# Squares of the two GLA halves kept in f32 and added by VectorE before one product with ones

**Profile.** How to read it: one execution, slowest core, us unless ns; L and a number is a source line. 1 busy time by engine, 2 the same in 40 slices (tenths; PEclk the granted TensorE clock), 3 DMA queues, 4 the chain that set the end, 5 groups by cost and what they waited for, 6 DMA issues and landing times.

```text
span 849.6 us, 18293 instructions; the slowest of 8 cores (844.0 to 849.6 us)
## 1 busy us (share of the span) xinstructions
PE 795.0 (94%) x5716; PEld 474.9 (56%) x5716; DVE 482.5 (57%) x916; ACT 429.9 (51%) x734; POOL 419.3 (49%) x430
## 2 busy tenths in 40 slices
PE   3888999999999999999999999989999999999991
PEld 0546656657566657656657656645555555554440
DVE  2445667667577667677767677632221122214998
ACT  1546567567577567567557567343111111114674
POOL 5233676583776683766673666561211221111554
PEclk9999999999999999999999999999999999999996
DMA  8937475534544534435721235852517221011773
GB/s 116 161 71 118 59 159 113 134 80 107 106 125 113 130 83 106 113 95 114 165 71 58 89 94 112 158 159 76 100 19 131 50 50 51 1 51 50 246 231 149
DMA packets 52860, 89.49 MB, mean 105 GB/s; under 512 B 30192, under 2 KB 35328, under 8 KB 51616
## 3 DMA queue, kind: packets, MB, share of 16 engines
q1 hardware_dynamic: 41872, 58.88, 24.5%
q0 software_dynamic: 10896, 29.45, 21.8%
HBM read 85.18 MB, written 26.28 MB: 131 GB/s over the span
## 4 chain that ended last, share of the span: by engine, by line
PE 80%; DVE 5%; issue 5%; ACT 4%; DMA 4%; POOL 1%; DVEq 0%; ACTq 0%; SPq 0%; POOLq 0%
PE PS L705 31%; PE PS L878 25%; PE PS L718 11%; PE PS L940 2%; DMA wu<-wp 2%; DVE xtp L1465 2%; PE PS L770 2%; PE PS L773 1%; PE PS L731 1%; ACT scr L1189 1%; PE PS L806 1%; DVE vbf L1334 1%; DMA S<-s 1%; ACT xn L1202 1%; PE PS L808 1%
## 5 line engine op out<-in xcount | busy, mean ns | idle before, releaser
L705 PE MATMUL PS<-xT,wu 128*128 128x512 bf16 x944 | 221.3, 381 | 4.4 <-DMA wu<-wp 3.2
L705 PEld LDWEIGHTS PS<-xT,wu 128*128 128x128 bf16 x944 | 89.0, 98 | 96.5 <-issue 7.4
L461 POOL TENSOR_TENSOR mT<-m,thb 128x413 bf16<-128x413 f32 (+1 forms) x40 | 42.2, 1056 | 161.2 <-DVE thb L1432 161.2
L878 PE MATMUL PS<-xT,wu 128*128 128x413 bf16 (+1 forms) x640 | 118.9, 338 | 0.6 <-DVE so L1396 0.6
L878 PE MATMUL PS<-onT,wu 128*128 128x413 bf16 (+1 forms) x640 | 118.8, 338 | 0.0
L533 POOL CAST S0b<-S 128x1024 bf16<-128x1024 f32 x32 | 42.1, 1315 | 126.0 <-DVE S L1388 66.1
L1426 DVE SCALAR_TENSOR_TENSOR m<-tha,PS 128x413 f32<-128x413 bf16 (+1 forms) x40 | 23.4, 585 | 135.8 <-PE PS L878 130.8
L718 PE MATMUL PS<-wu,xT 128*128 128x256 bf16 x768 | 89.4, 272 | 6.1 <-DVE vbf L1334 3.7
L878 PEld LDWEIGHTS PS<-xT,wu 128*128 128x128 bf16 x640 | 62.2, 98 | 49.8 <-issue 0.8
L878 PEld LDWEIGHTS PS<-onT,wu 128*128 128x128 bf16 x640 | 62.2, 98 | 48.8
L1157 ACT ACTIVATE tha<-PS 128x413 bf16<-128x413 f32 (+1 forms) x40 | 20.7, 517 | 134.6 <-PE PS L878 134.5
(11 more groups left out here) (157 smaller groups left out, 1273.4 us busy)
## 6 DMA issues: line engine op xcount, KB each, us to landing
S<-s SPq DMA_DIRECT2D x32, 512.0 KB, 6.3
s<-S SPq DMA_DIRECT2D x32, 512.0 KB, 4.0
wu<-wp POOLq DMA_DIRECT2D x20, 512.0 KB, 9.8
wu<-fw POOLq DMA_DIRECT2D x8, 1024.0 KB, 9.7
xtp<-xtok SPq DMA_DIRECT2D x16, 512.0 KB, 5.1
y<-xn SPq DMA_DIRECT2D x16, 512.0 KB, 3.6
onT<-wp POOLq DMA_DIRECT2D x7, 512.0 KB, 14.7
xT<-xb POOLq DMA_DIRECT2D x3, 1024.0 KB, 13.4
```

What stands on the lines that cost most here:

```text
L461: e.tensor_tensor(mT[:, dc, t0:t0 + n], m1[k % 2][:, 0:n], thb[k % 2][:, 0:n], op=ALU.add).then_inc(mt_pool.s, mt_pool.up(k))
L705: mm = e.matmul(bank[:], lhsT=wslot(st.p, piece)[:, col:col + 128], rhs=xT[:, c, X0 + st.t0:X0 + st.t0 + BLK], start=(c == 0), stop=(c == 7))
L878: mm = e.matmul(bank[:, 0:n], lhsT=wu[:, 2 * (dc % 3) + q // 2, w0:w0 + 128], rhs=rhs, start=(c == 0), stop=(c == 7))
```

**Starting point.**

- time, median of 3 runs: 850.43 us (849.95 to 850.66)
- profiled execution, its own time: 851.51 us
- its span on the slowest core (core 1): 849.6 us
- spans of the 8 cores: 844.0 to 849.6 us
- PE busy: 795.0 us, 94%
- DVE busy: 482.5 us, 57%
- ACT busy: 429.9 us, 51%
- POOL busy: 419.3 us, 49%
- chain that ended last: PE 80%, DVE 5%, issue 5%, ACT 4%, DMA 4%
- granted TensorE clock: 0.983 to 0.991 by core

**Reference program.**

```python
def _head_rmsnorm(o, g):
    o = o * lax.rsqrt(jnp.mean(o * o, axis=-1, keepdims=True) + NORM_EPS)
    return o * g.astype(jnp.float32)

o_a, s_gla_new = _chunk_gated_linear(q, k, v, log_alpha, s_gla)      # (B, T, 4, 256)
o_a = _head_rmsnorm(o_a, gla_norm_g).reshape(B, T, GLA_V).astype(x.dtype) * jax.nn.silu(gr)
...
o_b, s_hgrn_new = _chunk_gated_linear(qh, kh, ih, log_f, s_hgrn)     # (B, T, 8, 128)
o_b = _head_rmsnorm(o_b, hgrn_norm_g).reshape(B, T, HGRN_V).astype(x.dtype) * jax.nn.silu(hr)
```

**Change tried.** ScalarE writes the squares of the two GLA halves as f32 into `rst`, which is free at that time, where it wrote them as bf16 into `sqr[1]`. VectorE adds the two, right behind the `dve_og` of the second half, and writes the sum as bf16 to `sqr[1][:, 0]`. TensorE makes one product with ones of that sum in place of two accumulated products. ScalarE's logarithm waits for the sum before it overwrites `rst`, and the squares wait until GpSimd has read `rst` of the block before.

```diff
-    sqr = [sb.alloc(f"sqr{x}", [128, 2, 512], BF16) for x in range(2)]
+    sqr = [sb.alloc(f"sqr{x}", [128, 2 - x, 512], BF16) for x in range(2)]
@@ pe_ssq
-        e.wait_ge(sq_act.s, sq_act.at(p.i, 3 if h == 2 else h))
+        if h == 2:
+            e.wait_ge(sum_dve.s, sum_dve.at(p.i))
+        else:
+            e.wait_ge(sq_act.s, sq_act.at(p.i, h))
         bank = pe_bank(e, ("ssq", p.i, h), rstd_act, p.i, "ln", h)
         if h == 2:
-            e.matmul(bank[:], lhsT=ones_h[:], rhs=sqr[1][:, 0, :], start=True, stop=False)
-            mm = e.matmul(bank[:], lhsT=ones_h[:], rhs=sqr[1][:, 1, :], start=False, stop=True)
+            mm = e.matmul(bank[:], lhsT=ones_h[:], rhs=sqr[1][:, 0, :], start=True, stop=True)
@@ act_square
-        if p.i > 0:
-            e.wait_ge(ssq_done.s, ssq_done.at(p.i - 1, o if o < 2 else 2))
-        e.activation(out=sqr[o // 2][:, o % 2, :], in_=PS[:, RING + o % 2, :], func=AF.Square).then_inc(
+        if p.i > 0 and o < 2:
+            e.wait_ge(ssq_done.s, ssq_done.at(p.i - 1, o))
+        elif p.i > 0:
+            e.wait_ge(on_pool.s, on_pool.at(p.i - 1, 3))
+        out = sqr[0][:, o, :] if o < 2 else rst[3 - o][:, 0, :]
+        e.activation(out=out, in_=PS[:, RING + o % 2, :], func=AF.Square).then_inc(
             sq_act.s, sq_act.up(p.i, o))
@@ act_rstd_ln
+        if h == 0:
+            e.wait_ge(sum_dve.s, sum_dve.at(p.i))
@@ dve_step (and the same at k == 0 of dve_merge)
             dve_og(e, p, 3)
+            dve_sum(e, p)
         if gr is not None:
             dve_update(e, i - 2, 0)
@@ new function
+    def dve_sum(e, p):
+        e.wait_ge(sq_act.s, sq_act.at(p.i, 3))
+        if p.i > 0:
+            e.wait_ge(ssq_done.s, ssq_done.at(p.i - 1, 2))
+        e.tensor_tensor(sqr[1][:, 0, :], rst[1][:, 0, :], rst[0][:, 0, :], op=ALU.add).then_inc(
+            sum_dve.s, sum_dve.up(p.i))
```

More of the change, by code:

```diff
@@ L243, in build_program @@
     s0_dve, so_dve, son_dve = sig("s0_dve"), sig("so_dve"), sig("son_dve")
-    mrg_dve, z_dve, ln_dve = sig("mrg_dve"), sig("z_dve"), sig("ln_dve")
+    mrg_dve, z_dve, ln_dve, sum_dve = sig("mrg_dve"), sig("z_dve"), sig("ln_dve"), sig("sum_dve")
     ebl_pool, qe_pool, conv_pool = sig("ebl_pool"), sig("qe_pool"), sig("conv_pool")
```

**Forecast.** TensorE was taken to bound the kernel, waiting for VectorE in most steps. Terms +7.7 us (11 waiting steps), +0.6 us (remaining steps) and -1.1 us (removed matmuls) gave about +7 us: 857.5 us, 8 chances in 10 for 852 to 862 us.

**Effect.** The kernel now needs 2.2% more time.

The changed kernel takes 870.58 us (median of 4 runs) beside 850.54 us for the kernel before: 20.0 us more, ratio 1.0222 with a 95% interval of 1.0209 to 1.0236. It is slower, as forecast, but by nearly three times the 7 us of the forecast.

What follows compares the result with a forecast made beforehand.

Steps and rivals of the forecast that it cites:

- TensorE waits for VectorE's copy ahead of Gv in 11 steps: Before Gv, TensorE idles until VectorE, running without a gap, has copied the first Hv bank: 11 times, 4.9 us in all.
- the very figure of the forecast: In the 11 waiting steps, each longer by the whole addition at about 0.7 us: +7.7 us.
- the removed matmul gains nothing there: In steps waiting ahead of Gv, TensorE reaches the wait sooner, leaves no earlier; 16 removed matmuls are 0.23 us each.
- a 2.23 us wait of the scan for ScalarE hides the addition: In the four b = 1 steps the scan's wait for ScalarE covers VectorE's addition, so the removed matmul counts.
- f32 squares cost what bf16 squares cost: On ScalarE, squares written in f32 cost the same as in bf16.
- The 1.1 us that the forecast took off: In the four b = 1 steps and the merge stage the removed matmul counts: -1.1 us.
- the addition costs about 0.7 us: In VectorE's gapless stretch, priced from a same-size product of two f32 SBUF tiles: 0.64 us, or 1.15 us beside working GpSimd.
- The 0.6 us for remaining steps: Remaining steps with b other than 1 had slack below one addition: perhaps +0.2 us each, +0.6 us.
- The rival by which VectorE's lateness is absorbed: The wait before Gv only replaces later TensorE idle time; removed matmuls show, about 848 us; faster by over 0.2%: chance 0.07.

**Why the prediction was right in its direction and wrong in its size.**

The main cause: the added VectorE operation, which reads two tiles in SBUF, meets a GpSimd product that also reads SBUF, and stands still until it is done. In 7 of its 16 places it took 1.96 to 2.01 us in place of 0.68 us, and the waits of TensorE that follow also dropped its granted clock to half. With one of the two inputs taken from PSUM (and max in place of add), it took 0.68 us everywhere and the kernel 856.93 us in place of 870.58 us.

- That TensorE waits for VectorE's copy ahead of Gv in 11 steps, behind a stretch in which VectorE has no gap: right, the waits occur in the same 11 steps. That they grew by 7.7 us, from 4.9 to 12.6 us, the very figure of the forecast, is luck. About 0.2 us of the growth in most steps is only that TensorE comes one matmul sooner, and where the addition was long the rest of the lateness went into two new waits, 7.1 us in all.
- That the removed matmul gains nothing there: right. With one of the two products left out and nothing added, the time was 0.9995 (0.9982 to 1.0008) of the kernel before; the wait ahead of Gv grew from 4.9 to 7.0 us.
- That in steps with b = 1 a 2.23 us wait of the scan for ScalarE hides the addition, and that f32 squares cost what bf16 squares cost: the trace agrees. No such step waits ahead of Gv after the change either, and a square takes 0.60 us in place of 0.59 us. The same addition put into the kernel before, with bf16 squares and both products kept, gave 1.0256 (1.0223 to 1.0288), the whole loss. The 1.1 us that the forecast took off for the removed matmul in these steps and in the merge stage was not measured by itself.
- That the addition costs about 0.7 us, between 0.64 us beside a quiet GpSimd and 1.15 us beside a busy one: this is the step that failed. The 1.15 us was half of the 2.29 us that a merged row gave for two products of the same size. Taken singly, in the trace of the kernel before, one took 1.69 us and the other 0.68 us, and the long one, from 366.38 us, ended 0.55 us behind a GpSimd product (ns min/median/max of the two, then GpSimd's row):

```profile
L1275 DVE SCALAR_TENSOR_TENSOR keT<-th,g x2: 678/1186/1693, 366.4 to 368.0; 128x512 bf16<-128x512 f32 x2
...
365.33 2.19 POOL L499 TENSOR_TENSOR QE<-sq,Eb 128x512 bf16<-128x512 f32 x1
```

So it is not a slower rate that can be averaged in, but a wait to the end of one GpSimd instruction. In the changed kernel an addition starts at 373.82 us, GpSimd's product ends at 375.28 us, the addition at 375.83 us. The sixteen additions took 20.1 us, 1.26 us each. The trace of the kernel before had shown what was in the way, two products that run until 360.30 us, across the place behind 359.12 us where the addition was to go:

```profile
357.41 2.89 POOL L545 TENSOR_TENSOR kmask<-s_kt,identb 16x512 bf16<-16x512 bf16 x2
```

With these products moved to the end of the step the same two-input addition took 0.68 us in all steps.

- A term was missing: the clock. Each long addition leads to TensorE waits of about 0.4, 0.7 and 1.15 us within 3.5 us, two of them new, since the sums of squares wait for banks that the delayed state update frees. Behind them the granted clock fell to 0.50 in 4 to 6 of the 7 steps, depending on the core, and the 32 matmuls of Gv took 5.0 to 5.3 us in place of 3.65 us; in the kernel before it fell in none. With 49 idle-filling matmuls in these waits and VectorE just as late, the clock stayed up and the kernel took 861.75 us, 8.5 us less by the ratios.
- Without collision and clock the change cost 5.3 us (856.93 beside 851.62 us; by the ratio 3.0 to 6.7 us), where the forecast had 7 us. The 0.6 us for remaining steps had no steps to stand for: of the 12 steps with b other than 1, the first finishes no outputs and the other 11 are those that wait. And where a step can be compared alone it became 0.59 us longer (30.47 to 31.06 us), not 0.7 us. The rival by which VectorE's lateness is absorbed and the time falls to 848 us is out.

By differences of the ratios, the loss is about 5 us for the short addition, about 8.5 us for the lower clock, and 5 to 6 us for the seven long additions themselves; each of the three is uncertain by 2 to 3 us. Taken step by step the long additions cost more, 1.3 us in each of seven steps (a step of 31.06 us becomes one of 32.38 us), 9 us in all. About 3 us of that is offset: with the short operation TensorE also waits 1.0 us in three steps for the copy of the sampled tokens' outputs, and with the long additions these waits are absent.

**What to carry to other kernels.**

Before putting a VectorE instruction with two SBUF inputs into a stretch that another engine waits for, look in the timeline at what GpSimd runs at that time: the price here was not the instruction's duration but what was left of GpSimd's instruction, and an input in PSUM avoided it. Look at single durations, since the mean of a merged row hides a wait in one of its members. A matmul removed ahead of a wait gave nothing here, and 0.68 us of VectorE in the stretch waited for cost 0.59 us a step. When TensorE's waits grow from a few tenths to 2 us within a few microseconds, compare its granted clock and the duration of the next matmuls too, because the slower matmuls can cost as much as the waits: here 10.6 us of TensorE's busy time beside 8.9 us of its idle time.

**What the runs showed of the hardware that was not expected.**

- The two engines block each other by order of arrival. The addition came 0.42 us after the start of GpSimd's 1.88 us product and took 2.01 us; in another step it came ahead of it, took 0.68 us, and GpSimd's product took 2.34 us. Begun 0.72 us after the start, an addition took 1.71 us. It ended 0.55 us behind GpSimd's product, as did all the long ones. An operation of the same size with one input in PSUM took 0.675 to 0.678 us in all steps. The Trainium skill, "SBUF — State Buffer", section "SBUF: two separate sides", describes the pair of ports that VectorE and GpSimd share as a lock that the first to come holds for its whole instruction; these durations agree.
- TensorE's clock fell to 1.2 GHz behind waits of which none was over 1.15 us. It did not in every step: on the slowest core the step at 177 us had the same three waits (0.35, 0.66 and 1.15 us) and ran its 32 matmuls in 3.65 us, and the step at 246 us with 0.37, 0.66 and 1.15 us took 5.32 us. What tells these two apart is not settled.
